# Hybrid decoder layer: latent keys evicted through the values' buffer, recurrence one tile later, attention rows of the tail in other banks

**Profiler page.** How to read it: one execution, slowest core, us unless ns; L and a number is a source line. 1 busy time by engine, 2 the same in 40 slices (tenths; PEclk the granted TensorE clock), 3 DMA queues, 4 the chain that set the end, 5 groups by cost and what they waited for, 6 DMA issues and landing times.

```text
span 1953.7 us, 24693 instructions
## 1 busy us (share of the span) xinstructions
PE 1846.4 (95%) x8884; PEld 1548.0 (79%) x8884; DVE 1314.4 (67%) x1375; ACT 885.0 (45%) x991; POOL 109.9 (6%) x75
## 2 busy tenths in 40 slices
PE   1999999999999999898999996999999999999995
PEld 1877888888888888787888885888888888888884
DVE  5898766678678678666666546566656666665555
ACT  4544455645645644553434443434443444443342
POOL 0000000130130130130000000000000000000000
PEclk9999999999999999999999998999999999999998
DMA  9996546558657657644675652666666666665552
GB/s 382 359 350 242 194 168 224 193 170 284 219 169 270 217 174 258 204 151 152 231 287 203 215 193 86 232 230 208 223 231 227 210 224 224 226 206 177 189 194 76
DMA packets 116497, 423.45 MB, mean 217 GB/s; under 512 B 13008, under 2 KB 13264, under 8 KB 115920
## 3 DMA queue, kind: packets, MB, share of 16 engines
q1 hardware_dynamic: 116432, 422.57, 61.7%
HBM read 420.42 MB, written 2.10 MB: 216 GB/s over the span
## 4 chain that ended last, share of the span: by engine, by line
issue 61%; PE 30%; POOL 4%; DVE 3%; ACT 1%; DMA 1%; SPq 0%; POOLq 0%; DVEq 0%; ACTq 0%
PE PS L797 9%; PE PS L799 9%; PE PS L798 9%; POOL dec L194 2%; DVE ada_acc L1147 1%; POOL dec L195 1%; PE PS L815 1%; DMA zT<-in_ada 1%; DVE wlo L1140 1%; PE PS L939 1%; PE PS L832 1%; PE PS L857 0%; POOL dec L190 0%; ACT whi L449 0%; POOL stat L752 0%
## 5 line engine op out<-in xcount | busy, mean ns | idle before, releaser
L1140 DVE TENSOR_TENSOR wlo<-raw,whi 128x1024 fp32r<-128x1024 f32 x600 | 731.5, 1222 | 464.3 <-ACT whi L449 463.9
L449 ACT ACTIVATE whi<-raw 128x1024 fp32r<-128x1024 f32 x600 | 629.8, 1053 | 758.8 <-PE PS L799 686.9
L797 PE MATMUL PS<-whi,hT_hi 128*128 128x512 f32 x1792 | 710.6, 397 | 13.6 <-DVE wlo L1140 7.6
L799 PE MATMUL PS<-whi,hT_lo 128*128 128x512 f32 x1792 | 700.3, 391 | 0.0
L798 PE MATMUL PS<-wlo,hT_hi 128*128 128x512 f32 x1792 | 700.3, 391 | 0.0
L797 PEld LDWEIGHTS PS<-whi,hT_hi 128*128 128x128 f32 x1792 | 338.4, 189 | 87.5 <-issue 6.2
L799 PEld LDWEIGHTS PS<-whi,hT_lo 128*128 128x128 f32 x1792 | 337.9, 189 | 71.8
L798 PEld LDWEIGHTS PS<-wlo,hT_hi 128*128 128x128 f32 x1792 | 338.4, 189 | 67.5 <-issue 0.2
L797 PE MATMUL PS<-whi,cT_hi 128*128 128x512 f32 (+1 forms) x608 | 239.2, 393 | 9.5 <-DVE wlo L1140 7.1
L799 PE MATMUL PS<-whi,cT_lo 128*128 128x512 f32 (+1 forms) x608 | 236.8, 390 | 0.0
L798 PE MATMUL PS<-wlo,cT_hi 128*128 128x512 f32 (+1 forms) x608 | 236.8, 389 | 0.0
(11 more groups left out here) (203 smaller groups left out, 1070.2 us busy)
## 6 DMA issues: line engine op xcount, KB each, us to landing
ada_raw<-in_ada SPq DMA_DIRECT2D x142, 512.0 KB, 4.8
raw<-in_w_gate SPq DMA_DIRECT2D x88, 512.0 KB, 4.3
raw<-in_w_up SPq DMA_DIRECT2D x88, 512.0 KB, 4.3
raw<-in_w_down SPq DMA_DIRECT2D x88, 512.0 KB, 4.3
raw<-in_w_start SPq DMA_DIRECT2D x80, 512.0 KB, 4.4
raw<-in_w_hf SPq DMA_DIRECT2D x32, 512.0 KB, 4.9
raw<-in_w_hq SPq DMA_DIRECT2D x32, 512.0 KB, 5.1
raw<-in_w_hi SPq DMA_DIRECT2D x32, 512.0 KB, 4.1
```

Source lines behind the costliest of these rows:

```text
L449: nc.scalar.activation(whi[:, pl.slot(c), 0:w], raw[:, pl.slot(c), 0:w], ACT.Copy)\
L797: nc.tensor.matmul(o, hi[:, kt, tok], whi[:, s, cols], start=start, stop=False)
L799: last = nc.tensor.matmul(o, lo[:, kt, tok], whi[:, s, cols], start=False, stop=stop)
L1140: nc.vector.tensor_tensor(wlo[:, s, 0:w], raw[:, s, 0:w], whi[:, s, 0:w].bitcast(F32), ALU.subtract)\
```

**Timings so far.**

- median of three runs: 1955.16 us (1954.36 to 1957.7)
- the profiled execution's own time: 1955.46 us
- span of the profile: 1953.7 us
- TensorE busy: 1846.4 us (95%)
- VectorE busy: 1314.4 us (67%)
- ScalarE busy: 885.0 us (45%)
- stretch 386 to 526 us (first turn): TensorE busy, granted clock: 136.39 of 140 us, 0.99
- stretch 526 to 670 us (second turn): 139.82 of 144 us, 0.96
- stretch 670 to 814 us (third turn): 139.79 of 144 us, 0.98
- stretch 814 to 868 us (most of the tail): 48.25 of 54 us, 0.94
- stretch 885 to 960 us (output projection begins): 69.43 of 75 us, 0.95

**Task.**

```python
hq, hf, hi, hg, cq, ckv, kr, gate_a, gate_b = jnp.split(h @ w_in, split_idx, axis=-1)
q = jax.nn.silu(hq); f = lb + (1.0 - lb) * jax.nn.sigmoid(hf); k = 1.0 - f; v = hi
o = hgrn2_chunked(q, k, v, jnp.log(f))
o = rmsnorm(o, g_hg_out) * jax.nn.silu(hg)
y_a = o @ w_o_hg
q_m = rmsnorm(cq, g_q_lora) @ w_uq            # q_nope, q_rope
kv = rmsnorm(ckv, g_kv_lora) @ w_ukv          # k_nope, v_m
att = causal_block_attention(q_full, k_full, v_m)
y_b = att @ w_o_mla
merged = jax.nn.sigmoid(gate_a) * y_a + jax.nn.sigmoid(gate_b) * y_b
y = merged @ w_out
x = x + ga_m * rmsnorm(y, g_post_mix)
h = rmsnorm(x, g_pre_ffn) * (1.0 + sc_f) + sh_f
x = x + ga_f * rmsnorm((silu(h @ w_gate) * (h @ w_up)) @ w_down, g_post_ffn)
```

**Change tried.** The latent keys are evicted into `v` instead of `side`, one tile earlier and without the wait for the gated output; the latent values, which also go to `v`, then wait until the keys are transposed. The steps of the recurrence from the first decay on come one tile later, and the tiles that carry a piece of the modulation sums (`ADA_TURN`) move. In the tail, row pairs 2 and 3 are transposed at tile 11 instead of tile 1, into the bank pair that the evicted values have left, and row pairs 6 and 7 after output tile 3 instead of 0.

```diff
-        ADA_TURN = [4, 5, 9, 12, 15] + list(range(18, 18 + ADA_G * ADA_P - 5))
+        ADA_TURN = [7, 10, 13, 16] + list(range(17, 17 + ADA_G * ADA_P - 4))
...
-        DECAY = [7 + 3 * L // 2 for L in range(len(LEVELS) + 1)]
-        T_CROSS, T_SUM, T_OG, T_OSQ, T_ON = DECAY[-1] - 2, DECAY[-1], 19, 20, 21
+        DECAY = [8 + 3 * L // 2 for L in range(len(LEVELS) + 1)]
+        T_CROSS, T_SUM, T_OG, T_OSQ, T_ON = DECAY[-1] - 2, DECAY[-1], 20, 21, 22
...
-            return XB + u % 2 if u < HALF else XA + u % 2 if u < KP else XA + u % 4
+            return (XB, XB + 1, 2 * place_tail.pair(I_HI), 2 * place_tail.pair(I_HI) + 1)[u] if u < HALF else XA + u % 2 if u < KP else XA + u % 4
...
-                if t == 23:
-                    if back is not None:
-                        act.wait_ge(sig("o_gated"), back + 1)
-                    from_pair(pl, I_UK, T_UR - 1, side[:])
+                if t == 22:
+                    from_pair(pl, I_UK, T_UR - 1, v[:])
...
                 if t == 26:
+                    act.wait_ge(sig("k_transposed"), g + 1)
                     from_pair(pl, I_UV, T_HF - 1, v[:])
...
-                if t in (3, 4):
-                    rows_high(2 * t - 6)
-                    rows_high(2 * t - 5)
+                if t == 4 or t == 14:
+                    rows_high(2 * (t > 4))
+                    rows_high(2 * (t > 4) + 1)
...
-                for u in {2: (4, 5), 3: (6, 7), 11: (8, 9), 13: (10, 11), 28: (12,), 29: (13,), 30: (14,), 31: (15,)}.get(c, ()):
+                for u in {2: (4, 5), 5: (6, 7), 11: (8, 9), 13: (10, 11), 28: (12,), 29: (13,), 30: (14,), 31: (15,)}.get(c, ()):
...
-                if 0 <= before and u not in (HALF, HALF + 1, KP + 2, KP + 3):
+                if u not in (0, 1, 2, 3, HALF, HALF + 1, KP + 2, KP + 3):
                     pe.wait_ge(sig("rows_low"), before + 1)
...
-                    transpose_group(side, XB).then_inc(sig("k_transposed"), 1)
+                    transpose_group(v, XB).then_inc(sig("k_transposed"), 1)
...
-                if t in (0, 1):
-                    if t == 0:
-                        pe.wait_ge(sig("f_sigmoid"), NG)
-                    transpose_rows(2 * t)
-                    transpose_rows(2 * t + 1)
+                if t == 0:
+                    pe.wait_ge(sig("f_sigmoid"), NG)
+                    transpose_rows(0)
+                    transpose_rows(1)
+                if t == 11:
+                    pe.wait_ge(pair_free[place_tail.pair(I_HI)], place_tail.freed(I_HI) + 1)
+                    transpose_rows(2)
+                    transpose_rows(3)
                 if t == DECAY[0] - 2:
-                    pe.wait_ge(sig("rows_low"), HALF)
+                    pe.wait_ge(sig("rows_low"), 2)
                 recur(place_tail, t, NG - 1)
             pe.wait_ge(sig("level5_merged"), NG)
+            pe.wait_ge(sig("rows_low"), HALF)
             transpose_rows(4)
...
-                for u in {0: (6, 7), 8: (8, 9), 10: (10, 11), 25: (12,), 26: (13,), 27: (14,), 28: (15,)}.get(c, ()):
+                for u in {3: (6, 7), 8: (8, 9), 10: (10, 11), 25: (12,), 26: (13,), 27: (14,), 28: (15,)}.get(c, ()):
...
-                if t in (4, 5):
-                    rows_low(2 * t - 8)
-                    rows_low(2 * t - 7)
+                if t == 6 or t == 15:
+                    rows_low(2 * (t > 6))
+                    rows_low(2 * (t > 6) + 1)
...
-                for u in {3: (4, 5), 4: (6, 7), 12: (8, 9), 14: (10, 11), 29: (12,), 30: (13,), 31: (14,), 32: (15,)}.get(c, ()):
+                for u in {3: (4, 5), 6: (6, 7), 12: (8, 9), 14: (10, 11), 29: (12,), 30: (13,), 31: (14,), 32: (15,)}.get(c, ()):
```

**Predicted.** TensorE, busy for 95% of the span, was taken to bound the kernel, so only its idle time could be won. 5.8 + 1.9 + 2.7 + 1.6 = 12.0 us off 1955.2 gave 1943 us, range 1936 to 1951.

**Effect.** The kernel needs nearly the same time, 0.34% less.

The changed kernel takes 1949.56 us (median of 7 runs, 1948.3 to 1950.99) against 1957.06 us for the kernel before in the same 7 rounds (1954.36 to 1958.01). The ratio is 0.9966, with a 95% interval of 0.9956 to 0.9976: faster by a third of a per cent, some 7 us, where 12 were forecast.

The account below looks back on a forecast made before the run.

Parts of the forecast that it names:

- The first stop of the tail: Tail, before the second pair of attention rows: TensorE's whole 5.8 us wait for VectorE's split of the first pair goes.
- The second stop: Before rows 6 and 7: TensorE's 5.6 us wait shrinks by 1.9 us, with some 3.7 us left at tile 6.
- The turns: Three turns: 2.7 us won of TensorE's 12.5 us of waits for low halves and the first decayed level.
- the way to end slower: Normalisation and rotation collide on VectorE: each turn waits 4 us more, tail 5 us, about 1960 us; slower had chance 0.03.
- The waits for low halves: In the three turns, 8.8 us: low half of tile 22 precedes normalisation, most waiting moves to tiles 23 and 24.
- The keys' eviction: In the turns: latent keys' eviction no longer waits for the gating, 8.1 us on ScalarE; no separate share.
- The clock: Tail, stretch 814 to 868: with a stop gone the granted clock rises, 0.03 of 54 us, 1.6 us.

Follow-up runs that it names:

- the tail's part alone: Kernel before with only the tail's row pairs moved (2 and 3 to tile 11, 6 and 7 after output tile 3): 1938.94 us, ratio 0.9919.
- the later recurrence alone: Kernel before with recurrence one tile later, modulation pieces moved and latent keys through `v`, tail rows as before: 1951.0 us, ratio 0.9975.

**Why the prediction was wrong in the turns and right in the tail.**

The change won 10.1 us in the tail and the start of the output projection, lost 3.8 us in the turns, and so took 0.9966 of the time before where about 0.994 was forecast. The main cause of the gain is that TensorE no longer stands still for 5.8 us in the tail, and of the shortfall that it stands still for a new 2.0 us in each of three turns. With the output gate's product put back by one tile, and nothing else, those stops were gone, the turns took 7.8 us less in the trace, and the kernel took 1936.8 us instead of 1949.6. The 5.0 us between these two gains lie outside the turns, 2.5 of them before the first, and are not explained.

**The first stop of the tail: right.** I took all 5.8 us for the row pairs 2 and 3 that no longer wait for the first pair. Nothing waits there any more, and the tail up to row pair 4 fell from 67.04 to 57.93 us. The 9.1 us are more than the stop: some 2.1 us of clock went with it, and eight matmuls of the later recurrence now lie behind row pair 4.

**The second stop: right in size and place.** I expected the rows moved to tile 6 to stand behind the normalisation, which moved to tile 6 as well, and TensorE to wait 3.7 us in place of 5.6. It waited 3.7 us, and in VectorE's order the split stood right behind the normalisation (899.39 to 905.04 us). How a normalisation of 5.7 us makes a wait of 3.7 was not worked out, so the exact size was in part luck. What I did not see is that the stop is made by the meeting of two parts of the change. With the tail's part alone there was no stop (1938.9 us), with the later recurrence alone there was none either, and with row pairs 6 and 7 put back to their old tiles in the changed kernel it went too (1942.3 us, 7.2 us faster).

**The turns: wrong, and this is the step that failed.** I took 2.7 us off 12.5 us of stops, because the low half of tile 22 goes ahead of the normalisation. The stops grew to 18.1 us, and the turns from 444.9 to 448.7 us. I had followed only the low halves on VectorE's list, and left out the bank pair. The output gate's sums lie in one of two bank pairs, and tile 18 writes into that pair again, so it waits for VectorE's product of them. Before, that product stood at tile 19 and the sum over the values (2.6 us of matmuls) lay between tiles 17 and 18. The later recurrence puts the product to tile 20 and the sum behind tile 18: the release comes later and the matmuls that covered it are gone. The trace shows tile 18 starting at 586.80 us, 0.24 us behind the product's end. Moving the product back took out all three of these stops, and no longer wait came in their place at the tiles behind; only in the third turn did a longer low clock take most of it back. I had named longer waits in the turns as the way to end slower, but for another reason, normalisation and rotation pushed together on VectorE, and at 4 us in each turn; the stops grew by 1.9 us in each.

The overview of the Trainium skill (Trainium Architecture — The Big Picture, "Inside one NeuronCore") says that each engine has an instruction stream of its own and that they meet only through semaphores. The trace agrees: the product waited for no data, only for a low half, a modulation piece and another low half ahead of it in VectorE's stream, 582.16 to 585.35 us.

**The waits for low halves: wrong in size.** I had most of them move from tile 22 to tiles 23 and 24, with a small gain. They moved there (2.3 and 1.7 us in each turn), but their sum rose from 8.8 to 12.0 us. With the first decayed level these waits went from 12.5 to 12.0 us, where I had put 9.8. At tile 22 VectorE now idles 4.2 us for the high half, which stands on ScalarE behind the square of the recurrence's output, and that square waits 7.8 us for TensorE's sums. Only the first decayed level's 3.7 us were won.

**The keys' eviction: not on the path.** The forecast named its freedom from the gating as one of the changes in the turns, without a share of its own. It has none: with the eviction alone moved, the kernel took 1956.1 us, ratio 1.0002. ScalarE's wait for the gated output (8.1 us) was idle time of an engine that nobody waited for.

**The clock: right in sign, too small.** I took 1.6 us for a stop that is gone in the tail. The two long stops of the kernel before cost some 2.1 and 3.0 us in clock, and the remaining one of 3.7 us some 2.4 us. These come from comparing stretches with the same matmuls, with and without the stop: 65.82 and 57.93 us for the first; 37.53 and 28.98 us, with 5.6 us of stop, for the second; 36.57 and 30.88 us, with 3.3 us more of stop, for the remaining one. So a stop of 3.7 to 5.8 us cost a third to two thirds of its length again. From the tail to the first gated rows the clock gave 2.4 us, as it fell once instead of twice. In the turns it gave another 1.8 us, with five falls of 1.7 us in place of six, although the stops grew. I had not foreseen that, and it hid a third of the new stops.

The sum was 12.0 us: 5.8 and 1.9 from the stops of the tail, 1.6 from the clock, 2.7 from the turns. Measured between the two profiles: 7.7 from those two stops and 2.4 from their clock, minus 3.8 in the turns, and minus 0.6 before the first turn, 5.6 in all; the median of the runs moved by 7.5. The turns are the term that failed: 6.5 us off, about the whole difference between the forecast and the profiles.

**What to carry to other kernels.**

When a stage is shifted against a stream of tiles, list for every tile each thing that its first instruction waits for, the release of its output banks as well as its operands, and look for what shifts together with the release: here one product a tile later cost 6.1 us of stops, where the first decayed level had won 3.7 and the eviction nothing. Two moves that are each good can land on the same tile of the same in-order engine, so time each alone as well as both. And price a stop of the bounding engine with what the clock loses behind it, from a stop of like length in the same trace, and count only the time in which the engine works at the low clock: what falls into the stop itself costs nothing.

**What the runs showed of the hardware that was not expected.**

A stop of 2.0 us was enough to lower TensorE's clock in two of three turns. In the changed kernel's first turn (start, duration, instruction):

```profile
435.78 0.49 PE L796 MATMUL PS<-whi,cT_hi 128*128 128x512 f32 x1 [2.03 <-DVE side L1451]
436.11 0.39 PE L797 MATMUL PS<-wlo,cT_hi 128*128 128x512 f32 x1
...
437.39 0.63 PE L796 MATMUL PS<-whi,cT_hi 128*128 128x512 f32 x1
437.82 0.63 PE L797 MATMUL PS<-wlo,cT_hi 128*128 128x512 f32 x1
438.25 0.63 PE L798 MATMUL PS<-whi,cT_lo 128*128 128x512 f32 x1
```

The first matmuls behind the stop still run at the full clock: the next two start at 436.11 and 436.33 us, 0.22 us apart. From 437.4 us on they are 0.43 us apart, which is the lower of the two levels (1.2 instead of 2.4 GHz). The fall comes over a microsecond after the stop has ended, where nothing is idle, and yet it belongs to the stop: with the gate's product put back and this stop gone, the clock was 1.00 in the same stretch, 432 to 444 us. The clock also fell where nothing waited: from 508 to 520 us it was 0.86 with TensorE busy throughout, behind 24 matmuls of one column each (508.39 to 511.12 us).

```profile
508.00:520.00 12.00, 12.00 (x64) 10.20 (x63) 2.81 (x4) 5.04 (x5) 0.00 (x0) 0.86 0.44 156
```

The Trainium skill (TensorE: Matmul & The Clock Gate, "What's actually happening") has a gate that passes half the pulses after idleness and all of them after activity. The two spacings in the rows above, 0.22 and 0.43 us, agree with these two levels.

Neither brings the fall every time. The third turn had the same stop of 2.0 us with the clock at 1.00 from 732 to 744 us, and in the kernel before the same 24 matmuls (505.88 to 508.61 us) were followed by a clock of 1.00 from 508 to 520 us. What decides it is not shown here.
